# Evicting the values of a gated recurrence from PSUM on ScalarE instead of VectorE

### What is the reference?

```python
def chunked_gated_recurrence(q, k, v, log_f):
    '''S_t = diag(f_t) S_{t-1} + k_t v_t^T ; o_t = S_t^T q_t'''
    ...
def hgrn2_mixer(h, w_in, w_out, lower_bound, norm_w):
    proj = jnp.einsum('btd,de->bte', h, w_in)
    q, fx, i, z = jnp.split(proj, 4, axis=-1)        # i is the value v
    f = lb + (1.0 - lb) * jax.nn.sigmoid(fx)
    log_f = jnp.log(f)
    k = (1.0 - lb) * jax.nn.sigmoid(-fx)
    o = chunked_gated_recurrence(q, k, i, log_f)
    o = rms_norm(o) * norm_w
    o = o.reshape(B, T, BRANCH_WIDTH) * jax.nn.silu(z)
    return jnp.einsum('bte,ed->btd', o, w_out)
```

### Which lines change?

The copy of a unit's value from its PSUM bank to SBUF (128 x 512, float32 to bf16) goes from VectorE's list to ScalarE's, as an activation with the function Copy. Its four places in ScalarE's list of a head are new; its waits and its semaphore stay the same.

```diff
+        def act_V(U):
+            if not 0 <= U < 64:
+                return
+            act.wait_ge(v_ps, U + 1)
+            if U >= 8:
+                act.wait_ge(o_ps, U - 7)
+            act.activation(v_tm[U % 8].rearrange("p t n -> p (t n)"), banks[V_BANK[U % 4]], AF.Copy).then_inc(v_ok, 1)
...
             act_tF(base + 5)
             act_ExpN(base - 2)
+            act_V(base + 1)
             act_E2(base + 2)
...
             act_tZ(base + 5)
+            act_V(base + 2)
             if h == -1:
                 act_h0(3)
             act_aa(base + 2)
...
             act_sq(base + 2)
             act_g(base + 4)
+            act_V(base + 3)
             act_kp(base + 6)
             act_aa(base + 3)
             act_LnN(base - 1)
...
             act_g(base + 7)
             act_E2(base + 5)
+            act_V(base + 4)
             act_ExpN(base + 1)
             act_tF(base + 8)
...
-        def dve_V(U):
-            if not 0 <= U < 64:
-                return
-            dve.wait_ge(v_ps, U + 1)
-            if U >= 8:
-                dve.wait_ge(o_ps, U - 7)
-            dve.tensor_copy(v_tm[U % 8].rearrange("p t n -> p (t n)"), banks[V_BANK[U % 4]]).then_inc(v_ok, 1)
...
             dve_kT(base + 1)
-            dve_V(base + 1)
             dve_qt(base + 1)
...
-            dve_V(base + 2)
             dve_kT(base + 2)
...
             dve_qt(base + 3)
-            dve_V(base + 3)
             dve_scan(base + 5)
...
             dve_kT(base + 4)
-            dve_V(base + 4)
             dve_mask(base + 3)
```

### What does the profiler show before the change?

One profiled execution on the slowest core, in us unless ns is written; L12 is line 12 of the kernel. 1 busy time (PEld: TensorE's weight loads), 2 busy tenths in 40 slices (PEclk: granted clock), 3 DMA queues, 4 the chain that ended last, 5 costly groups with the idle time before them and its releaser, 6 DMA issues.

```text
span 1376.7 us, 29100 instructions; the slowest of 8 cores (1365.4 to 1376.7 us)
## 1 busy us (share of the span) xinstructions
PE 1184.1 (86%) x9188; PEld 673.1 (49%) x9320; DVE 838.1 (61%) x1474; ACT 735.4 (53%) x1263; POOL 659.1 (48%) x516
## 2 busy tenths in 40 slices
PE   0289999999999999996498885879999999987995
PEld 0146666666666666664244442544445444443442
DVE  0137777777777777776164551166666666665775
ACT  1346766777667777773135534455555555541221
POOL 1035766777766777777265541011211212212877
PEclk9989999999999999998699998999999999999998
DMA  9913434434311111103953323010301102201443
GB/s 177 240 56 63 63 63 62 64 62 63 63 32 33 32 33 32 33 17 57 192 144 102 120 92 76 5 28 1 59 5 32 32 1 60 50 32 61 138 152 125
DMA packets 21029, 94.67 MB, mean 69 GB/s; under 512 B 3216, under 2 KB 3472, under 8 KB 16656
## 3 DMA queue, kind: packets, MB, share of 16 engines
q0 software_dynamic: 9216, 47.32, 20.8%
q1 hardware_dynamic: 11664, 45.48, 10.1%
HBM read 123.33 MB, written 16.78 MB: 102 GB/s over the span
## 4 chain that ended last, share of the span: by engine, by line
PE 61%; ACT 11%; DVE 9%; issue 9%; DMA 6%; POOL 3%; ACTq 0%; DVEq 0%; POOLq 0%; SPq 0%
PE pair L673 13%; PE pair L498 8%; PE pair L485 7%; PE pair L509 7%; PE pair L524 7%; ACT sb_arena L1014 6%; DMA sb_oT<-ada_w 3%; PE bank L697 3%; PE pair L749 3%; PE bank L732 3%; DVE sb_arena L1255 2%; DVE sb_arena L1247 2%; ACT sb_hT L959 2%; DMA sb_arena<-hg_w_out 2%; PE bank L537 1%
## 5 line engine op out<-in xcount | busy, mean ns | idle before, releaser
L673 PE MATMUL pair<-sb_arena,sb_oT 128*128 128x512 bf16 x1001 | 230.6, 389 | 15.0 <-DMA sb_arena<-hg_w_out 13.7
L337 POOL TENSOR_TENSOR sb_arena<-sb_arena,sb_den 128x512 f32<-128x512 f32 x64 | 66.7, 1042 | 283.4 <-DVE sb_den L1269 283.4
L673 PEld LDWEIGHTS pair<-sb_arena,sb_oT 128*128 128x128 bf16 x1024 | 102.5, 100 | 138.4 <-issue 25.9
L1247 DVE TENSOR_TENSOR sb_arena<-sb_arena 128x1024 bf16<-128x1024 bf16 x124 | 109.7, 885 | 54.6 <-ACT sb_arena L1014 54.6
L1014 ACT ACTIVATE sb_arena<-pair 128x1024 bf16<-128x1024 f32 x124 | 126.6, 1021 | 28.7 <-PE pair L749 27.4
L201 POOL TENSOR_TENSOR sb_arena<-sb_arena 128x512 f32<-128x512 f32 x64 | 68.1, 1064 | 149.8 <-DVE sb_arena L1094 145.0
L328 POOL TENSOR_TENSOR sb_arena<-sb_arena 128x1024 f32<-128x1024 f32 x32 | 80.7, 2523 | 120.4 <-ACT sb_arena L972 120.4
L697 PE MATMUL bank<-sb_hT,sb_arena 128*128 128x512 bf16 x493 | 120.5, 386 | 14.6 <-ACT sb_arena L983 13.3
L498 PE MATMUL pair<-sb_hT,sb_arena 128*128 128x512 bf16 x497 | 120.8, 386 | 8.7 <-ACT sb_arena L831 7.9
L524 PE MATMUL pair<-sb_arena,sb_hT 128*128 128x128 bf16 x2048 | 124.2, 221 | 0.0
L509 PE MATMUL pair<-sb_hT,sb_arena 128*128 128x512 bf16 x510 | 122.4, 383 | 1.1 <-DVE sb_arena L1085 0.2
(11 more groups left out here) (115 smaller groups left out, 2238.6 us busy)
## 6 DMA issues: line engine op xcount, KB each, us to landing
out<-sb_arena SPq DMA_DIRECT2D x32, 512.0 KB, 2.9
sb_oT<-ada_w POOLq DMA_DIRECT2D x12, 1024.0 KB, 15.3
sb_arena<-sw_w_in POOLq DMA_DIRECT2D x9, 1024.0 KB, 9.3
sb_oT<-xT SPq DMA_DIRECT2D x4, 2048.0 KB, 18.5
sb_arena<-hg_w_fz POOLq DMA_DIRECT2D x16, 512.0 KB, 9.1
sb_arena<-hg_w_qv POOLq DMA_DIRECT2D x16, 512.0 KB, 6.8
sb_arena<-x SPq DMA_DIRECT2D x16, 512.0 KB, 4.4
sb_arena<-out SPq DMA_DIRECT2D x16, 512.0 KB, 4.2
```

The source lines that it names most:

```text
L673: mm = pe.matmul(banks[(tt % 2) * 2 + nb], oT[:, e, tt * 128:(tt + 1) * 128], wo[L][e // 4][:, e % 4, nb * 512:(nb + 1) * 512], start=(e = ...
L1247: dve.tensor_tensor(p_, p_, Mk[o % 2][:, 1 - b, :, :].rearrange("p h t -> p (h t)"), ALU.mult).then_inc(pm1_ok, 1)
```

### How long did it take before?

| | before |
|---|---|
| median of 3 runs | 1376.48 us (1374.65 to 1376.49) |
| the profiled execution | 1377.69 us |
| span of its slowest core | 1376.7 us (the eight: 1365.4 to 1376.7) |
| busy: TensorE, VectorE, ScalarE, GpSimd | 1184.1, 838.1, 735.4, 659.1 us |
| one head, from a UU at 317.32 us to the same one at 353.10 us | 35.8 us |
| busy in 300 to 350 us: TensorE, VectorE, ScalarE, GpSimd | 48.98, 38.20, 36.95, 37.48 us |
| TensorE's longest waits, 150 to 650 us: transpose L537 for GpSimd's L219 | 5.4 us in 7 waits |
| the state update L565 for VectorE's value copy L1077 | 1.3 us in 1 wait |

### What happened to the run time?

Change in run time: +2.5%.

The changed kernel took 1410.74 us (median of 4 runs, 1409.17 to 1411.08) beside 1376.03 us for the kernel before: a ratio of 1.0254, 95% interval 1.0241 to 1.0266. It is 34.7 us slower. The forecast was slower, but by 10 us.

A forecast was written before the change was run, and what follows sets the result against it. The prediction took TensorE to bound the recurrence; added waits of 6.4, 3 and 3 us, less 2.5 us returned by VectorE, were summed to +10 us: 1386 us, range 1374 to 1398 us, with chance 0.70 of slower.

The forecast's parts named there:

- the bound: In the recurrence TensorE sets the pace: busy 48.98 of 50 us between 300 and 350 us.
- the mechanism: ScalarE gains 64 x 0.59 = 38 us of copies, in a fixed order, between results that TensorE needs.
- The third copy makes the next norm matmul about 0.2 us late a head: ScalarE's logarithm, behind the copy, ends near 336.4 instead of 334.92, delaying the norm matmul: 0.2 us a head, 3 us.
- The same delay reaches the key products on GpSimd: A delay of over 1 us reaches the exponential feeding GpSimd's product and L219: perhaps 0.2 us a head more, 3 us.
- The first copy costs 0.8 us in each of the eight heads without modulation matmuls: TensorE waits for a head's first eviction on ScalarE where no modulation matmuls run ahead: 0.8 us in eight heads, 6.4 us.
- Shorter VectorE queues return 2.5 us: VectorE sheds 64 x 0.68 = 44 us that nobody waits for; its shorter queues may return 2.5 us.
- The strongest way to the other side: ScalarE's idle time swallows the waits; earlier VectorE masks and state updates shorten GpSimd's chain: 1372 us; chance of faster 0.13.

### Why the forecast had the right sign and a third of the size

The kernel became 34.7 us slower (1376.0 to 1410.7 us) because three of the four value copies of a head have the wrong place in ScalarE's in-order list, not because ScalarE has more to do: one stands ahead of results that TensorE and GpSimd are about to need, and two stand so far back that TensorE's state update waits for the copy itself. With the same 64 copies on ScalarE, and three of the four of each head moved by some places in its list, the kernel took 1378.1 us, a ratio of 1.0019 (0.9976 to 1.0061) to the kernel before. Of the 34.7 us, 28.8 arose within the recurrence (first to last state update, 558.8 to 587.6 us averaged over the eight cores). Sizes by step below are those of one core, on which it grew by 28.3 us. The copies are counted below in the order of ScalarE's list of a head: the first takes the value of the second unit, the third that of the fourth unit, and the fourth that of the next head's first unit.

The prediction named the bound and the mechanism rightly. TensorE was busy 48.98 of 50 us, VectorE's copy had held it only twice (2.7 us in 100 to 680 us), and what counted was where ScalarE's list holds back the norm matmul, the transpose and the state update. The steps it got wrong are terms of the sum:

- **The third copy makes the next norm matmul about 0.2 us late a head, 3 us in all.** It was 0.38 us a head, and 1.65 in the last: 6.9 us. The estimate let the copy start about 1.8 us after the projection's first matmul; the trace shows 2.10 us (490.93 to 493.03), with ScalarE standing 1.06 us for it.
- **The same delay reaches the key products on GpSimd and costs perhaps 0.2 us a head more, 3 us in all.** This is the term that failed most: 0.71 us a head, 9.6 us. The prediction had no row of GpSimd behind it, so the slack in front of the transpose was guessed; there was next to none: the key products started 1.08 us later, and TensorE, by then 0.38 us late itself, lost nearly all of the rest, 0.71 us. The path was the one that the prediction named: the delayed exponential of the norm feeds GpSimd's output product, which waits 1.04 us, and the key products, which need nothing of it, stand behind that product in GpSimd's list. A third of the whole recurrence loss thus shows up as TensorE waiting for GpSimd (5.7 us before, 16.0 after, in 100 to 680 us), an engine whose list was not edited. With only the third copy moved to behind that exponential, both terms went to zero and the kernel took 1395.0 us; with that copy put back on VectorE instead, 1396.5 us. The two cannot be told apart (ratios 1.0150, 1.0113 to 1.0187, and 1.0149, 1.0094 to 1.0205), nor can their recurrences, 574.2 and 574.3 us on one core: it is the copy's place that cost, not its work.
- **The first copy costs 0.8 us in each of the eight heads without modulation matmuls and nothing in the others, 6.4 us.** It cost 9.4 us: 1.33 us in each of five heads, 0.91 in one, 0.24 to 0.53 in the four heads with the short modulation matmuls, and nothing in the four with the long ones, nor in the first head and the last. The size came from one head, in which TensorE had waited 0.45 us for a transpose first, so the update came late anyway. On another core the update before the change came 5.34 us after ScalarE's square of the previous head's last output in heads 10 to 14 and 6.15 to 6.53 us in the four with short modulation matmuls; after it, in both kinds, 6.67 us. With this copy alone moved to ahead of that square, where ScalarE had stood idle 0.95 us, the term was 0.0 and the kernel took 1402.0 and 1402.2 us.
- **A term was missing.** The fourth copy stands behind an exponential that itself waits 0.55 us for GpSimd, and the first unit's state update needs it: 0.21 us in most heads, 3.8 us. It stayed when only the first copy (3.8 us) or only the third (4.5 us) was moved, in the latter though that exponential hardly waited any more (2.4 us in 100 to 640 us, 9.3 with the change); and it was gone when the fourth was moved together with both (-0.5 us); the fourth was not moved alone.
- **Shorter VectorE queues return 2.5 us.** With three copies moved on ScalarE's list and VectorE 41 us less busy (838.1 to 797.0), the time was that of the kernel before within its interval. The recurrence did get shorter, by 0.8 to 2.9 us on each of the eight cores and by 2.1 us on average (558.8 to 556.7), mostly in the last two heads, but nothing of that can be measured in the time. That VectorE's shorter list is the reason is not shown.
- **The rest of the program was taken as unchanged.** On the slowest core the recurrence grew by 29.8 us (559.4 to 589.2), the first state update came 2.5 us earlier, and the time from the last one to the end grew by 5.9 us, from 722.2 to 728.1: together the 33.2 us between the two spans. Of the 5.9 us, 4.4 lie ahead of the output projection's fifth matmul, which waits for the block of weights that lands last (13.7 us before, 17.2 after). This is the third copy once more. In the last head ScalarE stands 5.04 us for the projection of that copy, GpSimd's output product waits 7.08 us for the exponential behind it, and GpSimd issues the last weight transfers only after that product: averaged over the eight cores, the very last one 2.3 us after the start of the last state update, and 0.8 us ahead of it before the change. With only the first copy moved it stayed 2.4 us after; with only the third moved it was 0.3 us ahead. The wait, from the start of the matmul in front of it to the start of the one behind, went with it: 13.8 us before, 16.6 with the change, 16.4 with the first copy moved, 14.4 with the third moved. From this wait to the end the slowest core took 700.6 us before and 702.1 after; this 1.5 us stays open, as the cores of one execution differ by more (before, 694.4 us on a core with a granted clock of 0.968 and 700.6 us on the one with 0.962).

The strongest way to the other side had been that ScalarE's idle time (13 us in the 50 us from 300 to 350) swallows the waits. It did not, because that idle time lay elsewhere in the list: before the change ScalarE stood 3.0 to 4.1 us in one place of every head but the last, in front of the square of the second unit's output, while the copies were put where something awaited stood behind them or where they came too late themselves.

The Trainium skill, "Perfetto Trace Analysis", section "Optimizing Scalar/DVE Operations", says that handing some work to ScalarE may make sense if VectorE is saturated. The trace agrees with the condition: VectorE was not saturated here (38.20 of 50 us), and relieving it brought nothing that the time shows, even in the best order tried. The table in the Trainium skill's "VectorE: DVE Perf Modes", section "The TRN2 errata", gives 172 + 512 cycles at 1.2 GHz for ScalarE and 120 + 512 at 0.96 GHz for VectorE from PSUM to SBUF, from which an estimate is 570 and 658 ns; the traces measured 589 and 681 ns. The copy is thus really shorter on ScalarE, which is what makes the change look harmless.

### What carries over to other kernels?

Moving a small operation to a less busy engine costs what stands behind it in that engine's list, and what reads it if it stands too far back: ask for each place when its input arrives (here 1.06 us too late), when its result is needed and which awaited results it holds back, and follow those through the next in-order list too, as the dearest wait here came out at GpSimd. A place where the receiving engine waits anyway, or behind the awaited results, cost nothing here; the same 64 copies cost 34.7 us in the first order and none that could be measured in the other. When a term depends on how a head looks, read it in each kind of head rather than one.

### What did the hardware show that was not expected?

How rigid such a schedule is: on one core the second state update came 6.67 us after ScalarE's square in every one of the ten heads where the copy set it, and the growth of two of the steps was the same to 0.1 us in kernels that shared the place of the copy behind it (9.43, 9.44 and 9.36 us; 6.89 and 6.93 us). The parts did not add up as neatly. Averaged over the eight cores, the recurrence took 587.6 us with the change, 9.2 us less with the first copy moved, 15.1 less with the third and 30.9 less with the first, third and fourth. That leaves 6.6 us for the fourth, whose state update had come 3.8 to 4.5 us later in all; why it is more is not shown, since the fourth was not moved alone.
